# Two router searches, half slots, and one chunk of expert weights put elsewhere

### Which function is being tuned?

```python
def hierarchical_moe(h, w_group, b_group, w_router, b_router, w_gate, w_up, w_down):
    t = h.reshape(bsz * seq, d)                                   # 256 x 1024
    g_prob = jax.nn.softmax(t @ w_group + b_group, axis=-1)       # 4 groups
    g_w, g_idx = lax.top_k(g_prob, 1)
    e_logits = jnp.einsum('td,gde->tge', t, w_router) + b_router  # 4 x 8 experts
    e_sel = jnp.take_along_axis(e_logits, g_idx[:, :, None], axis=1)[:, 0]
    e_val, e_idx = lax.top_k(e_sel, TOP_K_INNER)                  # 2 of 8
    e_w = jax.nn.softmax(e_val, axis=-1) * g_w
    ...
    for g in range(N_GROUPS):
        a = jnp.einsum('td,edf->tef', t, w_gate[g])
        b = jnp.einsum('td,edf->tef', t, w_up[g])
        hid = jax.nn.silu(a) * b * comb[:, g, :, None]
        y = y + jnp.einsum('tef,efd->td', hid, w_down[g])
...
        x = x + hierarchical_moe(rmsnorm(x, g_ffn[i]), ...)
        gate = jax.nn.sigmoid(rmsnorm(x, g_ple[i]) @ w_ple_gate[i])
        x = x + gate * (p[i] @ w_ple_proj[i])
```

### Which lines change?

- The group scores and the 32 expert scores are laid out as ten rows of eight (the group row padded with four very low scores), and one search finds all ten maxima; a second finds the second largest of each of the eight expert rows. The counting of the largest load and the gap of the scores move behind the first selection (`count_dve`).
- The expert weights are cut into 192 chunks of 1 MB. Chunk 7 goes into the room of `PP` and stands last in the array in memory; all later chunks move up by one half slot, so that a slot no longer ends where a matrix group ends.
- `busy` is now called once for each slot, ahead of it.
- The projection of p stays in PSUM until pass 0 has read the gate chunks; its last quarter is made after `weigh(0)`.

```diff
+N_CHUNK = 24 * NP
+AWAY = 7
+
+
+def chunk_of(q, key, c):
+    return 24 * q + 8 * "gud".index(key) + c
+
+
+def place_in_stream(m):
+
+    return N_CHUNK - 1 if m == AWAY else m - (m > AWAY)
+
+
 def moe_order():
-    return [(k, NX * q + t) for q in range(NP) for k in "gud" for t in range(4)]
+    return [("moe", j) for j in range(N_CHUNK // 2)]
...
-        gu = sig("gu", [(q, k, t) for q in range(NP) for k in "gu" for t in range(4)])
-        dn = sig("dn", [(q, x) for q in range(NP) for x in ("f0", "f1", "f2", 0, 1)])
+        used = sig("used", range(N_CHUNK))
+
+        def gu(q, key):
+            return used.at(chunk_of(q, key, 7))
+
+        def dn(q, n):
+            return used.at(chunk_of(q, "d", 6 + n))
...
-            if name in ("g", "u"):
-                return [gu.at(n // 4, name, n % 4)]
-            if name == "d":
-                return [dn.at(n // 4, ("f0", "f1", "f2", 1)[n % 4])]
+            if name == "moe":
+                return [used.at(max(m for m in range(N_CHUNK) if m != AWAY and place_in_stream(m) // 2 == n))]
...
+        AWAY_AT = A(4096, 2048)
...
-        PB = (7, 5, 6, 0)
+        PB = (7, 5, 6, 4)
+
+        def project_p(e, h, ys=(0, 1)):
+
+            for y in ys:
+                for c in range(2):
+                    k = mm(e, ps[PB[h]][:, y * 256:y * 256 + 256],
+                           PPW[:, c, (2 * h + y) * 128:(2 * h + y) * 128 + 128], PT[:, c, :], c == 0, c == 1)
+            if ys[-1]:
+                k.then_inc(*ppm.up(h))
+
+        def evict_p(e, h):
+
+            e.wait_ge(*ppm.at(h))
+            e.activation(PP[:, 2 * h:2 * h + 2, :].rearrange("p a b -> p (a b)"), ps[PB[h]][:, :],
+                         ACT.Copy).then_inc(*pp.up(h))
 
         def route_pe(e):
-            w = PPW
-
-            def project_p(h):
-
-                for y in range(2):
-                    for c in range(2):
-                        k = mm(e, ps[PB[h]][:, y * 256:y * 256 + 256],
-                               w[:, c, (2 * h + y) * 128:(2 * h + y) * 128 + 128], PT[:, c, :], c == 0, c == 1)
-                k.then_inc(*ppm.up(h))
-
             e.wait_ge(l_xk, 32)
             e.wait_ge(l_pT, 16)
-            for h in range(3):
-                project_p(h)
+            for h in range(2):
+                project_p(e, h)
+            project_p(e, 2, (0,))
             e.wait_ge(*masked.at(0))
             mm(e, ps[3][:, 0:32], U, mk[:, 0, :], True, True)
             mm(e, ps[3][:, 32:64], U, mk[:, 1, :], True, False)
             mm(e, ps[3][:, 32:64], one, mk[:, 0, :], False, True)
             mm(e, ps[3][:, 64:96], one, mk[:, 0, :], True, False)
             mm(e, ps[3][:, 64:96], one, mk[:, 1, :], False, True).then_inc(*counted.up(0))
-            project_p(3)
+            project_p(e, 2, (1,))
...
             e.wait_ge(*logit.at(1))
-            first_max(GL, 4, gm, goh, gmin)
+            first_max(LGX, 10, mx1, OH1X, mn1)
             e.tensor_scalar(ngm, gm, -1.0, None, M).then_inc(*gmax.up("neg"))
             e.wait_ge(*vc.at())
-            for i in range(2):
-                e.tensor_tensor(em[:, i], EL[:, i], goh[:, i, :].unsqueeze(2).to_broadcast([128, 4, 8]),
-                                M).then_inc(*vc.up())
+            e.scalar_tensor_tensor(out=E2, in0=OH1[:, :, 8:40], scalar=-1e30, in1=LG[:, :, 8:40], op0=M,
+                                   op1=ADD).then_inc(*vc.up())
+            e.wait_ge(*vc.at())
+            first_max(E2X, 8, v2.rearrange("p i g -> p (i g)"), OH2X, mn2)
+            e.wait_ge(*vc.at())
+            e.tensor_tensor(E2, OH1[:, :, 8:40], OH2, ADD).then_inc(*vc.up())
             e.wait_ge(*vc.at())
             for i in range(2):
-                e.tensor_reduce(es[:, i, :], em[:, i].rearrange("p g e -> p e g"), AX, ADD).then_inc(*vc.up())
-            e.wait_ge(*vc.at())
-            first_max(es, 8, v1, oh1, e1min)
-            e.wait_ge(*vc.at())
-            e.scalar_tensor_tensor(out=e2, in0=oh1, scalar=-1e30, in1=es, op0=M, op1=ADD).then_inc(*vc.up())
-            e.wait_ge(*vc.at())
-            first_max(e2, 8, v2, oh2, e2min)
-            e.tensor_tensor(dv, v2, v1, SUB).then_inc(*gap.up(0))
-            e.wait_ge(*vc.at())
-            e.tensor_tensor(inb, oh1, oh2, ADD).then_inc(*vc.up())
-            e.wait_ge(*vc.at())
-            for i in range(2):
-                k = e.tensor_tensor(mask[:, i], inb[:, i, :].unsqueeze(1).to_broadcast([128, 4, 8]),
-                                    goh[:, i, :].unsqueeze(2).to_broadcast([128, 4, 8]), M)
+                k = e.tensor_tensor(mask[:, i], comb[:, i], goh[:, i, :].unsqueeze(2).to_broadcast([128, 4, 8]), M)
             k.then_inc(*masked.up(0))
             x1_lo(e, 1)
             e.wait_ge(*counted.at(0))
                                    op0=ADD, op1=M).then_inc(*vc.up())
             e.wait_ge(*vc.at())
             e.tensor_scalar(pos, pos, -1.0, None, ADD).then_inc(*slots.up(0))
+
+        def count_dve(e):
             e.tensor_reduce(cm, ps[3][:, 64:96], AX, ALU.max).then_inc(*vc.up())
             e.wait_ge(*vc.at())
             e.tensor_scalar(flag[:], cm, float(CAP), None, ALU.is_gt).then_inc(*flagged.up(0))
+            e.tensor_tensor(gap4, v2, v1, SUB).then_inc(*vc.up())
+            e.wait_ge(*vc.at())
+            e.tensor_tensor(gap4, gap4, goh, M).then_inc(*vc.up())
+            e.wait_ge(*vc.at())
+            e.tensor_reduce(dv, gap4, AX, ADD).then_inc(*gap.up(0))
...
+            def chunk(m):
+                p = place_in_stream(m)
+                if m == AWAY:
+                    e.wait_ge(l_vec, 32)
+                    v = AWAY_AT
+                else:
+                    if p % 2 == 0:
+                        busy(m // 24, 2 if m == N_CHUNK - 1 else 10)
+                        e.wait_ge(*loaded("moe", p // 2))
+                    v = slot("moe", p // 2)[:, p % 2 * 2048:p % 2 * 2048 + 2048]
+                return v.rearrange("p (r n) -> p r n", r=NX)
+
             def part(q, key, t):
 
                 bk = "gu".index(key)
-                wv = slot(key, NX * q + t).rearrange("p (c r n) -> p c r n", c=2, r=NX)
-                e.wait_ge(*loaded(key, NX * q + t))
                 if bk == 0:
                     e.wait_ge(*hc_.at(q // 2, t))
-                    if t == 0:
-                        e.wait_ge(*(silu.at(q - 1) if q else pp.at(3)))
+                    if t == 0 and q:
+                        e.wait_ge(*silu.at(q - 1))
                 elif t == 0:
                     e.wait_ge(*(hid.at(q - 1) if q else rw.at(0)))
-                for c in range(2):
+                for c in (2 * t, 2 * t + 1):
+                    m = chunk_of(q, key, c)
+                    w = chunk(m)
                     for r in range(NX):
                         x = CAP * (NX * (q % 2) + r)
-                        k = mm(e, ps[bk][CAP * r:CAP * r + CAP, :], HC[:, 2 * t + c, x:x + CAP], wv[:, c, r, :],
-                               t == 0 and c == 0, t == 3 and c == 1)
-                    if (q, key, t, c) == (ASK, "g", 0, 0):
-                        k.then_inc(*asked.up(0))
-                k.then_inc(*gu.up(q, key, t))
+                        k = mm(e, ps[bk][CAP * r:CAP * r + CAP, :], HC[:, c, x:x + CAP], w[:, r, :], c == 0, c == 7)
+                    k.then_inc(*used.up(m))
 
             def half(q, key):
                 for t in range(4):
                     part(q, key, t)
-                    if t < 3 or key == "g":
-                        busy(q, 10)
 
             def down_turn(q):
                 e.wait_ge(*hid.at(q))
                 e.wait_ge(*(b4.at(q - 1) if q else pot.at(0)))
+                if q == 0:
+                    e.wait_ge(*pp.at(3))
                 for f in range(4):
                     k = e.transpose(ps[4][:, f * 128:f * 128 + 128], HD[:, f * 128:f * 128 + 128], ident)
                 k.then_inc(*ctr.up(q))
@@ -1076,23 +1100,15 @@
             def down(q):
                 e.wait_ge(*b4.at(q))
                 for f in range(4):
-                    last = q == NP - 1 and f == 3
-                    wv = slot("d", NX * q + f).rearrange("p (n r m) -> p n r m", n=2, r=NX)
-                    e.wait_ge(*((l_lb, 32) if last else loaded("d", NX * q + f)))
                     for n in range(2):
                         if f == 0 and q:
                             e.wait_ge(*acc.at(q - 1, 1 + n))
-                        if last and n:
-                            busy(q, 5)
-                            e.wait_ge(*loaded("d", NX * q + f))
+                        m = chunk_of(q, "d", 2 * f + n)
+                        w = chunk(m)
                         for r in range(NX):
-                            k = mm(e, ps[5 + n][CAP * r:CAP * r + CAP, :], HT[:, f, CAP * r:CAP * r + CAP], wv[:, n, r, :],
+                            k = mm(e, ps[5 + n][CAP * r:CAP * r + CAP, :], HT[:, f, CAP * r:CAP * r + CAP], w[:, r, :],
                                    f == 0, f == 3)
-                        if f == 3:
```

(144 more changed lines are left out.)

1 line of the change is left out of this document (removed).

### What does the profiler show before the change?

How to read it: one execution, slowest core, us unless ns; L and a number is a source line. 1 busy time by engine, 2 the same in 40 slices (tenths; PEclk the granted TensorE clock), 3 DMA queues, 4 the chain that set the end, 5 groups by cost and what they waited for, 6 DMA issues and landing times.

```text
span 939.5 us, 14632 instructions
## 1 busy us (share of the span) xinstructions
PE 890.6 (95%) x6276; PEld 663.3 (71%) x6276; DVE 447.6 (48%) x775; ACT 311.6 (33%) x499; POOL 35.9 (4%) x39
## 2 busy tenths in 40 slices
PE   7999999999989799999989899999999999999997
PEld 6997735545445345454444389989999899999886
DVE  7785530211102111021110199999979977766642
ACT  6833210000000000000000088557686645545531
POOL 1000000000000000000000000133210000000000
PEclk9999999999999899999999999999999999999999
DMA  9997899999999999999999984643315636554301
GB/s 339 401 389 311 344 431 430 430 432 428 433 430 429 426 431 430 427 432 431 428 433 429 426 365 171 253 164 123 121 70 202 237 112 216 226 188 180 135 0 45
DMA packets 25383, 289.49 MB, mean 308 GB/s; under 512 B 2656, under 2 KB 5984, under 8 KB 7904
## 3 DMA queue, kind: packets, MB, share of 16 engines
q1 hardware_dynamic: 24592, 286.91, 74.4%
q10 hardware_dynamic: 720, 1.57, 0.5%
HBM read 287.43 MB, written 1.05 MB: 307 GB/s over the span
## 4 chain that ended last, share of the span: by engine, by line
PE 67%; DMA 22%; DVE 7%; ACT 2%; issue 2%; DVEq 0%; POOL 0%; ACTq 0%
PE ps L280 66%; DMA ring<-in_moe 19%; DVE wl L276 3%; DMA ring<-in_w_pg 3%; ACT wh L269 1%; DMA arena<-in_xT 0%; DVE arena L394 0%; PE ps L1073 0%; DVE arena L1966 0%; DVE arena L2037 0%; ACT h_h L1444 0%; DVE arena L1481 0%; DVE mg_l L1973 0%; DVE mix_l L624 0%; ACT arena L1450 0%
## 5 line engine op out<-in xcount | busy, mean ns | idle before, releaser
L276 DVE TENSOR_TENSOR wl<-ring,wh 128x1024 fp32r<-128x1024 f32 x150 | 180.5, 1237 | 34.1 <-ACT wh L269 34.0
L280 PEld LDWEIGHTS ps<-x_h 128*128 128x128 f32 x698 | 126.1, 189 | 84.6 <-issue 60.3
L280 PE MATMUL ps<-x_h 128*128 128x512 f32 x698 | 180.9, 405 | 0.0
L269 ACT ACTIVATE wh<-ring 128x1024 fp32r<-128x1024 f32 x150 | 151.7, 1050 | 55.2 <-PE ps L280 31.1
L280 PE MATMUL ps<-ring,arena 128*32 128x512 f32 x1216 | 147.1, 604 | 17.9 <-DMA ring<-in_moe 12.5
L1178 DVE SCALAR_TENSOR_TENSOR arena<-ps,arena 128x512 f32<-128x512 f32 x8 | 6.0, 751 | 247.5 <-PE ps L280 247.5
L280 PEld LDWEIGHTS ps<-ring,arena 128*32 128x32 f32 x1216 | 33.0, 110 | 91.3 <-issue 66.1
L280 PE MATMUL ps<-up_h,wh 128*128 128x256 f32 x352 | 85.8, 282 | 0.0
L280 PE MATMUL ps<-up_l,wh 128*128 128x256 f32 x352 | 82.1, 280 | 0.0
L280 PEld LDWEIGHTS ps<-up_h,wh 128*128 128x128 f32 x352 | 66.5, 189 | 0.2 <-issue 0.2
L280 PEld LDWEIGHTS ps<-up_l,wh 128*128 128x128 f32 x352 | 64.6, 188 | 0.0
(11 more groups left out here) (285 smaller groups left out, 1333.2 us busy)
## 6 DMA issues: line engine op xcount, KB each, us to landing
ring<-in_moe SPq DMA_DIRECT2D x75, 2048.0 KB, 42.6
arena<-in_moe SPq DMA_DIRECT2D x20, 2048.0 KB, 42.3
ring<-in_w_in SPq DMA_DIRECT2D x12, 2048.0 KB, 9.4
ring<-in_w_up SPq DMA_DIRECT2D x11, 2048.0 KB, 7.8
ring<-in_w_dn SPq DMA_DIRECT2D x5, 2048.0 KB, 7.7
ring<-in_w_out SPq DMA_DIRECT2D x4, 2048.0 KB, 16.2
arena<-in_w_in SPq DMA_DIRECT2D x1, 2048.0 KB, 27.8
ring<-in_moe SPq DMA_DIRECT2D x2, 1024.0 KB, 44.7
```

Of the source, the lines that this page charges most:

```text
L269: e.activation(wh(i), raw_piece(i), ACT.Copy).then_inc(*hi.up(i))
L276: e.tensor_tensor(wl(i), raw_piece(i), wh(i), SUB).then_inc(*lo.up(i))
L280: return e.matmul(o, l, r, start=first, stop=final, skip_group_check=True)
```

### What were the times without the change?

| | |
|---|---|
| time, median of 3 runs | 941.13 us (941.0 to 941.86) |
| the profiled execution's own time | 941.23 us |
| its span in the trace | 939.5 us |
| TensorE products (PE) busy | 890.6 us, 95% |
| VectorE (DVE) busy | 447.6 us, 48% |
| ScalarE (ACT) busy | 311.6 us, 33% |
| granted TensorE clock, mean | 0.993 |
| HBM read | 287.43 MB |

### What happened to the run time?

Change in run time: +1.0%.

| | before | changed |
|---|---|---|
| median | 941.5 us (941.0 to 941.92, 4 runs) | 951.04 us (949.19 to 952.06, 4 runs) |
| ratio | 1 | 1.0103, 95% interval 1.0091 to 1.0115 |
| span of the profiled run | 939.5 us | 949.6 us |
| TensorE busy | 890.6 us | 922.1 us |
| last product of the experts starts at | 538.30 us | 548.90 us |

What follows compares the result with a forecast made beforehand. The prediction took TensorE to become the limit of the expert stage: 35 + 0.8 less 16 to 21 gives 15 to 20 us more, the DMA gain worth nothing. It took 15.5 us, so 956.6 us, range 951.0 to 961.5.

Steps and rivals of the forecast that it cites:

- the two streams, weights over DMA and products on TensorE, run nearly level: In the expert stage, DMA needs 58.5 us for a pass's twelve slots and TensorE some 54 us, so DMA sets the end.
- the weights end 3.6 us sooner: On the DMA side of the expert stage, loading one chunk more ahead gains 2.4 us and shorter searches 1.2 us.
- this gain is worth nothing while TensorE is the limit: In the expert stage, the 3.6 us of DMA gain bring nothing, since the queue then waits for slots.
- the 134 dummies cost 35 us of TensorE's time: On TensorE in the expert stage, 832 dummies instead of 698, the 134 more at 0.26 us each, cost 35 us.
- TensorE absorbs 16 to 21 us of it: In the expert stage, 15.6 us of DMA waits and a few microseconds of gaps near the end take up added work.
- the late quarter of the projection adds 0.8 us net: On TensorE, the last quarter of the p projection adds about 0.8 us net.
- perhaps a microsecond comes back at the gate weights: Behind the experts, the gate weights are already there, which perhaps gives back a microsecond.
- the other side: In the expert stage, dummies fall into waits, DMA stays the limit: 937.5 us; chance of faster by over 0.2% was 0.05.

### Why was the prediction right in its direction, and which term was too large?

The kernel became 9.5 us slower, from 941.5 to 951.04 us, because TensorE, not DMA, now sets the end of the expert stage. The cause is the dummy products, by their number and by their place: their call moved from behind most slots to in front of every slot, which makes 832 of 698 and puts some into the middle of groups of equal products. With 692 of them the changed kernel takes 936.27 us, 5.3 us less than the kernel before. The kernel before with 828 takes 945.63 us, 4.0 us more: that is the number alone, at places where it cuts no group. The changed kernel with 828 of them moved to those same places takes 943.88 us, 2.8 us more than the 941.05 us of the kernel before measured beside it. The rest of the 9.5 us, 5.4 us against the kernel before with 828, is the place, which the prediction did not have, with 1.0 us for four dummies more at the end.

*That the two streams, weights over DMA and products on TensorE, run nearly level.* Right. DMA needs about 58.5 us for the weights of a pass; TensorE now takes 56.2 us for a pass without a gather and 61.0 us for one with it, 58.6 in the mean, and no DMA wait is left on it.

*That the weights end 3.6 us sooner (2.4 by chunk 7, 1.2 by the searches).* Right for the dry queue: 4.7 us lost before and 1.2 now. With 692 dummies 1.0 us is lost, and 3.4 us when chunk 7 is loaded late there, so 2.4 us are the chunk and 1.3 us the rest. The searches alone shortened by 1.0 us. With 692 dummies the gain shows at the end, as 5.3 us, 1.7 more than the forecast's 3.6. In the profiles 1.7 us of it arise between the last turn (four 128x128 products in the middle of a pass) and the first gate product behind the experts, 21.70 us against 23.36. The kernel before has three and five dummies ahead of its last two groups of eight products there, this one two; no run changed that alone, so it stays open.

*That this gain is worth nothing while TensorE is the limit.* Right for the chunk, and measured: with 832 dummies and chunk 7 loaded late the kernel takes 949.87 us, within the noise of the changed kernel, while the same edit with 692 dummies costs 2.9 us.

*That the 134 dummies cost 35 us of TensorE's time.* This term was too large, and it came near by a second effect. The price of 0.26 us each was busy time per record (216.1 us now against 180.9), and that counts the tail of each, over which the next product runs already. Ten in a row take 2.51 us up to the next expert product (288.45 to 290.96 in the changed kernel), 251 ns each. The Trainium skill ("TensorE: Matmul & The Clock Gate", "Back-to-back issue gap") has about 216 ns for the isolated gap between products of 512 columns at full clock, 29 us for 134 as an estimate from it; the measured 251 ns decides. Where they stand ahead of a scatter (the products that put the experts' results back to their tokens) they cost less still; the first scatter product behind a dummy takes 0.12 us up to the next, behind expert products 0.23. All in all: in the kernel before with 130 more, TensorE's work up to the last expert product grew by 26.9 us (388.9 to 415.8), 0.21 us each, and with 828 moved to the same places in the changed kernel by 27.7. In the changed kernel itself it grew by 32.8 us (to 421.7), because of their place, against 35.8 us in the sum with the projection of p.

*That TensorE absorbs 16 to 21 us of it, with 15.5 us left over.* This is the step that failed, together with the size above. The 15.5 us leave about 19 us absorbed; it absorbed 22.2 us (29.4 us idle before, 7.2 now). The prediction counted the waits whose releaser the profile names as DMA, 15.6 us, and a few more near the end. It left out most of those named "issue": up to the last expert product they were 9.2 us, of which 3.9 are left; 1.5 us more came from waits for ScalarE and VectorE. A wait of 0.6 us named "issue" stood before the scatter in six of the passes: in the kernel before, the second half of the last down slot follows the first at once, and TensorE then stands until ScalarE and VectorE have split the first half's result (0.6 and 0.7 us). Now ten dummies stand between the two halves and cover that.

Of what grew less, 0.8 us came from the clock. At the start of pass 4 the kernel jumps over a branch, and there TensorE stands; the profile names no releaser. The time of TensorE in stretches there (columns: stretch, length, busy time of each engine, granted clock, DMA share, GB/s), before:

```profile
308.00:312.00 4.00, 0.79 (x7) 0.58 (x5) 1.89 (x3) 0.60 (x1) 0.00 (x0) 1.00 1.03 434
312.00:318.00 6.00, 4.31 (x18) 1.34 (x19) 0.00 (x0) 0.00 (x0) 0.00 (x0) 0.50 1.02 425
318.00:321.00 3.00, 3.00 (x18) 1.94 (x20) 0.00 (x0) 0.00 (x0) 0.00 (x0) 0.87 0.98 412
```

and in the changed kernel:

```profile
318.00:321.00 3.00, 0.00 (x0) 0.00 (x0) 1.36 (x3) 0.60 (x1) 0.00 (x0) 1.00 1.02 431
321.00:327.00 6.00, 5.15 (x22) 2.84 (x26) 0.00 (x0) 0.00 (x0) 0.00 (x0) 0.72 1.02 425
```

Before, TensorE stood 4.9 us and then ran at 0.50, the 1.2 GHz level: the granted clock is 0.50 from 312 to 318 us. A slot with its dummies took 6.77 instead of 4.37 us. In the changed kernel it stood 3.9 us and the mean granted clock of the next 6 us was 0.72; a half slot and ten dummies took 5.08 instead of 3.5 us. The difference of the two losses, 2.4 and 1.6 us, is the 0.8. The Trainium skill (same page, "Part 1: The HAM clock gate") says that the throttled state is the default and that activity releases it; both traces agree, 0.50 after the standstill and 1.00 again once products had run (321 to 327 us before, 327 to 333 us in the changed kernel). The kernel with 692 dummies, with 19.1 us of DMA waits of at most 1.7 us, shows a mean clock of 0.993, the same as that with 832; so 140 dummies more gave the clock nothing that shows. No run leaves the dummies out, so what all of them are worth to the clock isn't shown.

*That the late quarter of the projection adds 0.8 us net.* It added 0.2 in the profiles: the first turn starts at 129.52 us and did so at 129.36; other executions of kernels with the same projection have it at 128.66 to 129.46, so 0.2 us is within their scatter. The gather began 1.3 us sooner (107.30 against 108.56), which paid for most of its 2.0 us.

*That perhaps a microsecond comes back at the gate weights, the first products behind the experts.* Right, by 1.3 us. Before, ScalarE did its first gate piece late, since the weights had only landed, and the split of the last result stood behind it; the changed kernel had that piece done long before. First before, then changed (columns as in the timelines, with the idle time ahead and its releaser):

```profile
538.30 1.07 PE L280 MATMUL ps<-ring,arena 128*32 128x512 f32 x8
539.28 1.06 ACT L269 ACTIVATE wh<-ring 128x1024 fp32r<-128x1024 f32 x1 [16.70 <-DMA ring<-in_w_pg]
540.24 1.06 ACT L1248 ACTIVATE y_h<-ps 128x512 fp32r<-128x512 f32 x2
...
541.64 0.36 PE L280 MATMUL ps<-sct,y_h 128*128 128x256 f32 x1 [2.28 <-issue]
...
544.68 0.60 PE L280 MATMUL ps<-ple_h,wh 128*128 128x256 f32 x3 [0.90 <-ACT ple_h L1435]
```

```profile
548.90 1.06 PE L296 MATMUL ps<-ring,arena 128*32 128x512 f32 x8
...
549.90 0.39 PE L296 MATMUL ps<-sct,y_h 128*128 128x256 f32 x1
550.03 0.60 ACT L1270 ACTIVATE y_h<-ps 128x512 fp32r<-128x512 f32 x1 [1.06 <-PE ps L296]
...
554.01 1.34 PE L296 MATMUL ps<-ple_h,wh 128*128 128x256 f32 x6 [1.32 <-ACT ple_h L1459]
```

From the last expert product to the first gate product it takes 5.1 us now and took 6.4.

The sum with what was measured: 32.8 us more work less 22.2 us of absorbed idle time, 10.6 us, less 1.3 us, 9.3 us; the runs show 9.5. The forecast of 15.5 us was 6 us too high, half of it by the work and half by the idle time. With the number of dummies alone (the kernel before with 828) the same sum is 26.9 less 21.8 less 1.3 us, 3.8 us, and the run shows 4.0. So the mechanism that the prediction had, more dummies on a TensorE that then sets the end, is worth 4.0 us with 130 of them, some 5 with all 134, and not 15.5. That 951.04 us came within reach of the forecast, just above its lowest value of 951.0, is luck: a cost that it did not have made up for a part of those that it had too large.

*That DMA stays the limit and 937.5 us come out, the other side.* It didn't happen, but the number is near that of the rest of the change without more dummies: 936.27 us with 692 of them.

One thing the prediction did not see at all: that the place of the dummies has a price beside their number. Moved behind the chunks, with 828 of them, the changed kernel takes 943.88 us, a ratio of 1.0031 to the kernel before instead of 1.0103, some 6.8 us less. The two profiles are 7.5 us apart. In them 3.8 us lie between the first turn and the last, by the cuts in groups of equal products (0.67 to 0.69 us in five of the seven passes, 0.33 in the first; the one with the standstill shows 0.1), and 1.0 us between the last turn and the gate products, where four dummies fewer stand. The rest lies where the two kernels have the same code: 0.9 us before the first turn, and 1.9 us behind the first gate product. Of these, 1.5 us are one more stretch at the lower clock in the changed kernel's profile: 32 products at the start of the gate took 5.53 us from 554.01 us on, at a granted clock of 0.72 from 553 to 556 and 0.71 from 556 to 559 us, and 3.98 us in the kernel with all 832 dummies and chunk 7 late, at 1.00. So that part belongs to the execution and not to the place of the dummies. With 692 dummies the number keeps TensorE from being the limit, and the place costs nothing that shows: the number of dummies makes TensorE the limit, and only then does their place count.

### What carries over to other kernels?

Where two streams run within a tenth of each other, count what a refactoring adds to the faster one before valuing what it takes from the slower one; a call that moves from "behind most" to "in front of each" is such an addition. Count as room all idle time of the engine in that stage, not only the waits whose releaser is named, since work added at the right place covers those too. And fill work goes where the engine would wait or change its kind of work anyway, not into the middle of a group of equal products.

### What did the runs show of the hardware?

- TensorE pays for changing between kinds of products: about 0.10 us from 128x32 products to the dummies (0.97 to 0.99 instead of 0.88 us for eight), and 0.11 us more for the first scatter product behind 128x32 products than behind a dummy (0.23 against 0.12 us).
- A group of ten dummies put ahead of a scatter costs less than its 2.5 us: in a pass in which TensorE waits for no DMA in either kernel, 20 more dummies made it 60.27 us (175.16 to 235.43) instead of 56.32 us (173.04 to 229.36), 3.95 us and not 5.0; 0.6 us of that is a wait that they cover.
- In the kernel with 692 dummies, whose DMA waits are of at most 1.7 us, 19.1 us in all, the granted clock is 1.00 from 120 to 300 us and from 330 to 560 us. After the standstill between, 3.7 us there and 4.9 us in the kernel before, it was 0.50. It isn't only long waits that do it: in the changed kernel's profile it fell to 0.50 (555 to 557 us) at the gate products behind waits of 0.4 and 1.3 us, and in another execution of nearly the same kernel (chunk 7 late) it stayed at 1.00 behind the same waits.
